# Two of the last eight tiles are weighed and added by GpSimd instead of VectorE

### What is the reference?

```python
def rmsnorm(x, g):
    y = xf * lax.rsqrt(jnp.mean(xf * xf, axis=-1, keepdims=True) + EPS)
    return (y * g.astype(jnp.float32)).astype(x.dtype)

def swiglu(x, wi, wo):
    a, b = jnp.split(x @ wi, 2, axis=-1)
    return (jax.nn.silu(a) * b) @ wo
...
    h = h + 0.5 * rmsnorm(swiglu(rmsnorm(h, n[4]), ffn2_wi[l], ffn2_wo[l]), n[5])
return h[:, N_META:]
```

### What was edited?

The first two of the eight tiles leave VectorE's list. GpSimd, after its last panel, waits for the same `rstd_ready`, weighs these two tiles with one instruction and adds them with another. Their store comes third of four in SyncE's order and waits for GpSimd's semaphore.

```diff
-QUARTERS = [(0, 1), (2, 3), (4, 5), (6, 7)]
+LAST_TILES, POOL_TILES = [(2, 3), (4, 5), (6, 7)], (0, 1)
...
+        pool_tiles = sem("pool_tiles")
...
-        TILES = {4: PAIRS, 6: PAIRS, 8: QUARTERS}
+        TILES = {4: PAIRS, 6: PAIRS, 8: LAST_TILES}
...
-            for t, u in QUARTERS:
-
-                sp.wait_ge(h_ready, tile_done(8, u))
+            for t, u in LAST_TILES[:2] + [POOL_TILES] + LAST_TILES[2:]:
+
+                if (t, u) == POOL_TILES:
+                    sp.wait_ge(pool_tiles, 2)
+                else:
+                    sp.wait_ge(h_ready, tile_done(8, u))
                 sp.dma_start(a["out"][:, t:u + 1, :], h[:, t:u + 1, META:LEN]).then_inc(stored, 16)
-            sp.wait_ge(stored, 16 * len(QUARTERS))
+            sp.wait_ge(stored, 16 * (len(LAST_TILES) + 1))
...
             ahead(PANELS - 1)
+            pool.wait_ge(rstd_ready, 9)
+            two = slice(POOL_TILES[0], POOL_TILES[1] + 1)
+            nc.gpsimd.tensor_tensor(tmp[:, two, 0:ROWS], tmp[:, two, 0:ROWS], bc(rstd[:, 0:ROWS], 1, 2), ALU.mult).then_inc(pool_tiles, 1)
+            pool.wait_ge(pool_tiles, 1)
+            nc.gpsimd.tensor_tensor(h[:, two, META:LEN], tmp[:, two, 0:ROWS], h[:, two, META:LEN], ALU.add).then_inc(pool_tiles, 1)
```

### What did one profiled run look like?

One profiled execution on the slowest core, in us unless ns is written; L12 is line 12 of the kernel. 1 busy time (PEld: TensorE's weight loads), 2 busy tenths in 40 slices (PEclk: granted clock), 3 DMA queues, 4 the chain that ended last, 5 costly groups with the idle time before them and its releaser, 6 DMA issues.

```text
span 1013.1 us, 21634 instructions
## 1 busy us (share of the span) xinstructions
PE 995.7 (98%) x8216; PEld 979.4 (97%) x8216; DVE 546.9 (54%) x905; ACT 486.4 (48%) x749; POOL 758.3 (75%) x596
## 2 busy tenths in 40 slices
PE   9999999999999999999999999999999999999996
PEld 7999999999999999999999899999999989999996
DVE  5946984457644444602764564476656674445103
ACT  6534334456664444544666634433255564444541
POOL 3896766656999888998486945676539639999993
PEclk9999999999999999999999989999999999999999
DMA  9564334343566555566453123443226736665661
GB/s 318 173 202 133 125 108 143 114 137 104 180 187 190 178 170 167 165 175 186 137 178 115 43 86 122 142 130 126 85 68 190 235 112 190 204 187 180 180 185 56
DMA packets 48346, 154.66 MB, mean 153 GB/s; under 512 B 6060, under 2 KB 11188, under 8 KB 48280
## 3 DMA queue, kind: packets, MB, share of 16 engines
q1 hardware_dynamic: 46128, 151.35, 48.7%
q10 hardware_dynamic: 2152, 2.38, 0.7%
HBM read 151.61 MB, written 2.10 MB: 152 GB/s over the span
## 4 chain that ended last, share of the span: by engine, by line
PE 90%; DVE 5%; ACT 3%; DMA 1%; issue 1%; SPq 0%; POOL 0%; DVEq 0%; ACTq 0%
PE panel L1710 71%; PE panel L1768 3%; PE aux L1869 3%; DMA memk<-in_mem_panels 1%; PE aux L2120 1%; PE aux L2131 1%; PE panel L1804 1%; PE aux L2094 1%; DVE h L1100 1%; DVE tmp L1094 1%; PE aux L2160 1%; PE aux L2083 1%; PE aux L2169 1%; PE aux L1776 1%; DVE xl L1083 1%
## 5 line engine op out<-in xcount | busy, mean ns | idle before, releaser
L630 POOL TENSOR_TENSOR wlo<-raw,whi 128x512 fp32r<-128x512 f32 x548 | 729.2, 1360 | 231.8 <-ACT whi L733 209.3
L1710 PE MATMUL panel<-xh,whi 128*128 128x256 f32 (+2 forms) x1440 | 415.6, 289 | 3.7 <-DVE xl L1083 1.3
L1710 PE MATMUL panel<-xh,wlo 128*128 128x256 f32 (+2 forms) x1440 | 409.2, 284 | 0.0
L1710 PE MATMUL panel<-xl,whi 128*128 128x256 f32 (+2 forms) x1440 | 408.8, 284 | 0.0
L733 ACT ACTIVATE whi<-raw 128x1024 fp32r<-128x1024 f32 x280 | 293.8, 1053 | 205.1 <-PE panel L1710 171.1
L1710 PEld LDWEIGHTS panel<-xh,whi 128*128 128x128 f32 x1440 | 272.7, 189 | 5.8 <-issue 2.4
L1710 PEld LDWEIGHTS panel<-xh,wlo 128*128 128x128 f32 x1440 | 272.6, 189 | 0.0
L1710 PEld LDWEIGHTS panel<-xl,whi 128*128 128x128 f32 x1440 | 271.7, 189 | 0.2
L1710 PE MATMUL panel<-hh,wlo 128*128 128x272 f32 (+1 forms) x352 | 100.4, 285 | 0.0
L1710 PE MATMUL panel<-hh,whi 128*128 128x272 f32 (+1 forms) x352 | 100.1, 284 | 0.0
L1710 PE MATMUL panel<-hl,whi 128*128 128x272 f32 (+1 forms) x352 | 100.0, 284 | 0.0
(11 more groups left out here) (337 smaller groups left out, 1590.2 us busy)
## 6 DMA issues: line engine op xcount, KB each, us to landing
raw<-in_panels SPq DMA_DIRECT2D x232, 512.0 KB, 3.5
raw<-in_down SPq DMA_DIRECT2D x32, 448.0 KB, 3.3
raw<-in_down SPq DMA_DIRECT2D x16, 512.0 KB, 3.6
memk<-in_mem_panels SPq DMA_DIRECT2D x4, 512.0 KB, 7.6
memx<-in_mem SPq DMA_DIRECT2D x4, 256.0 KB, 5.3
h<-in_x SPq DMA_DIRECT2D x1, 1024.0 KB, 8.4
spill<-h ACTq DMA_DIRECT2D x1, 1024.0 KB, 4.6
h<-spill ACTq DMA_DIRECT2D x1, 1024.0 KB, 7.7
```

Source lines behind the costliest of these rows:

```text
L630: ins = nc.gpsimd.tensor_tensor(wlo[:, slot, half], raw[:, slot, half], whi[:, slot, half].bitcast(f32), ALU.subtract)
L1710: ins = M(bank[:, 0:w], wt[:, slot, P * t:P * t + P], x[:, kk, c0:c0 + w], start=first and m == 0 and n == 0, stop=last and m == len(pairs ...
```

### How long did it take before?

| what | value |
|---|---|
| median of the timed runs | 1013.08 us |
| the profiled execution's own time | 1014.88 us |
| its span in the trace | 1013.1 us |
| busy share of the span: TensorE, VectorE, ScalarE, GpSimd | 98%, 54%, 48%, 75% |
| end of `rstd` on ScalarE | 1004.74 us + 0.42 us |
| stores of `out`: number, size of each, median time from issue to landing | 4, 256 KB, 2.4 us |

### Did it help?

New time over old: 1.0014, so close to no change.

The kernel after the change takes 1015.05 us (median of 22 runs, 1013.15 to 1017.13), beside 1013.49 us for the kernel before on the same chips (22 runs, 1012.09 to 1015.33). The ratio is 1.0014 with a 95% interval of 1.0008 to 1.0020, that is 0.8 to 2.0 us slower. The profiled execution took 1013.15 us with a span of 1011.4 us. This one span is shorter than the 1013.1 us of before, because what lies ahead of the change ended 3.4 us earlier in it (`rstd` was ready at 1001.79 us instead of 1005.16 us); from execution to execution the whole moves by more than the change is worth. The two executions differ in the granted TensorE clock between 560 and 600 us, 0.87 of full speed before and 0.96 after, where both kernels do the same work; by estimate that is 0.09 of 40 us, or 3.6 us. So the traces are compared from the end of `rstd` on.

The account below looks back on a forecast made before the run. The end was taken as bound by VectorE's row of eight instructions, then some 3 us of store landing. 1013.1 us plus 1.2 us, as the engines take turns, gave 1014.3 us; predicted 1014.2 us, range 1012.4 to 1016.0 us.

Parts of the forecast that it names:

- Where it acts: After TensorE's last matmul: VectorE's eight 128x512 instructions, 1005.19 to 1010.10 us, then some 3 us for the last store's landing.
- The main cause: In the end row, VectorE and GpSimd wait for each other's whole instruction: 6.1 us of work against 4.9 us before.
- A size that was off: GpSimd's two added 128x512 instructions at the end, about 1.26 us each, counted in full beside VectorE's six of 0.60 us.
- The step that failed: Last store lands 1.2 to 1.3 us later, less perhaps 0.1 us for colliding less with the store before it.
- The sum: Whole kernel: 1013.1 us before and 1.2 us more give 1014.3 us; the forecast was 1014.2 us.
- The rival: At the end, both engines overlap freely: VectorE ends 1.2 us sooner, time 1011.9 us; no chance of its own given.

### Why was the prediction right on the sign and the main cause, and wrong on the stores?

- **Where it acts.** It was predicted that only the last 8 us matter, VectorE's row of instructions after `rstd` and the landing of the last store. This fits: the last stretch, from `rstd` to the end, grew from 7.94 to 9.61 us in the traces, 1.67 us, and the timed runs give 0.8 to 2.0 us.
- **The main cause.** It was predicted that VectorE and GpSimd would not run side by side when VectorE reads and writes SBUF only. This is right, and it is the main reason why the change makes the kernel slower. GpSimd's two instructions held VectorE's six up by 1.07 us each, 2.14 us in all, and VectorE was spared two instructions worth 1.22 us: VectorE ended 5.86 us after `rstd` instead of 4.94 us, 0.92 us later. With GpSimd's two left out, the same six took 3.72 us. Eight subtractions on GpSimd in buffers that nobody else used stretched VectorE's unchanged eight from 4.94 to 12.39 us, so neither the shared tiles nor the semaphores are to blame. With the same GpSimd work cut into sixteen halves the row took 8.63 us and not 12.39 us, so the engines took turns by instructions. The Trainium skill, "SBUF — State Buffer", section "SBUF: two separate sides", has an exclusive lock there between a VectorE instruction with two SBUF inputs and a GpSimd instruction that reads SBUF, held for the whole instruction, and not a split of bandwidth. The trace agrees on the turns, with 1.07 us held up by an instruction whose own record is at least 1.26 us long.
- **A size that was off.** The prediction put GpSimd's instructions in at 1.26 us each, their shortest length alone, and so the row at 1.2 to 1.3 us more. They held VectorE up by 1.07 us each, and the row grew by 0.92 us. Part of a GpSimd instruction's own length lies outside the turn that it takes from VectorE: undisturbed, such instructions start 1.26 us apart, and 0.19 us of that did not hold VectorE up. The prediction's sum has a slip too: its 2.5 us of GpSimd's work from 1005.2 us end near 1007.7 us and not 1007.9 us, on which its time does not depend.
- **The step that failed.** It was predicted that the last store would land 1.2 to 1.3 us later "less perhaps 0.1 us as it collides less with the store before it". It collided more: the prediction did not hold SyncE's order against the times at which the tiles are ready. The first of VectorE's stores and GpSimd's were ready early, but GpSimd's stood third in SyncE's order behind one that was not; three stores then came within a microsecond, and the end came 3.75 us behind VectorE's row instead of 3.00 us. With GpSimd's store moved to the first place it was 2.99 us. These are readings of single traces; the timed ratios to the kernel before, 1.0014 for the change and 1.0001 with GpSimd's store first, point the same way, with intervals that overlap (1.0008 to 1.0020 and 0.9992 to 1.0010). A term of -0.1 us should have been +0.75 us.
- **The sum.** 0.92 and 0.75 us are 1.67 us by the traces, within the 0.8 to 2.0 us of the timed runs; predicted was 1.2 us. The two misses went opposite ways, which is why the total looked better than its parts. That the total came within 0.5 us is in part luck. The time of 1015.05 us lies in the range of 1012.4 to 1016.0 us, but the kernel before alone spreads over 3.2 us, so that says little for the parts.
- **The rival.** It was that both engines overlap freely and the time falls by 1.2 us. Free overlap would have gained 1.23 us with the stores in a good order, and 0.49 us in the order of the change, as the kernels without GpSimd's instructions show in their traces (6.71 and 7.45 us from `rstd` to the end, 7.94 us before).

### What carries over to other kernels?

Before work is moved from VectorE to an idle GpSimd, look in the trace for a VectorE instruction with two SBUF inputs that ran beside a GpSimd instruction reading SBUF. If it is stretched, most of GpSimd's instruction is added to VectorE's row, and the move pays only if what it takes off VectorE is longer than what it puts in (here 1.22 against 2.14 us). Where stores are issued in one order from one engine, put them in the order in which their data become ready: the third place for the first data cost 0.75 us. A change at the end of a long kernel is best read from the last event that it doesn't touch, since executions differ by more than it is worth.

### What did the runs show of the hardware?

- A 128x512 GpSimd subtraction of two SBUF inputs took 1.26 us alone at the shortest, and held up a VectorE instruction with two SBUF inputs by 1.07 us; a 128x256 one, 0.68 us from start to start when alone, held it up by 0.53 us. With both engines full they alternated one instruction each, at periods of 1.67 and 1.13 us.
- GpSimd's memset of 128x512, which reads nothing, held VectorE's two-input instructions up by nothing measurable (VectorE's last eight took 4.94 us with and without, one execution each). The Trainium skill, "SBUF — State Buffer", section "SBUF: two separate sides", lists two SBUF inputs as a conflict only against a GpSimd instruction that reads SBUF; the trace agrees by these 4.94 us.
- VectorE instructions that take one of their two inputs from PSUM (`panel` lies there) were not held up. The fence has two groups of VectorE's, from 870 to 985 us of the kernel before, where GpSimd is busy for 110.5 of the 115 us (count, busy us, mean ns, idle before). The first has two SBUF inputs and took 1352 ns in the mean, where one of this shape with GpSimd idle took 0.42 us. The second has one PSUM input and took 425 ns:

```profile
L1380 DVE TENSOR_TENSOR hid<-hid,sil 128x256 f32<-128x256 f32 x13 | 17.6, 1352 | 12.6 <-ACT sil L911 12.6
...
L1376 DVE TENSOR_TENSOR hid<-panel,xrstd 128x256 f32<-128x256 f32 x13 | 5.5, 425 | 15.8 <-PE panel L1710 15.8
```

- SyncE's issue of a 256 KB store took 0.37 to 0.42 us when spaced, and up to 0.50 us when three came within a microsecond. The slowest landing took 2.6 us in the kernel before, 2.7 us with GpSimd's tiles stored first, and 2.9 us after the change.
